# Down weights of the experts by pieces of 512 output columns and two row tiles

## Chip, cores, metric

The kernel runs on one NeuronCore of a Trainium2 chip. The metric is the device time of one execution in microseconds (us); the runs' median is compared. TensorE multiplies, VectorE and ScalarE work elementwise, GpSimd (POOL) and SyncE (SP) mostly issue transfers here. Sixteen DMA engines move data between HBM and the on-chip memory; the sums of TensorE stand in eight banks of 512 fp32 columns.

## What is computed

One step of a decoder trunk of two layers on 320 tokens (256 of a prompt, 64 of samples), model width 1024. Each layer has a mixer (gated MLP and a linear recurrence) and a channel mixer: a dense SwiGLU in layer 0, in layer 1 the best two of eight expert SwiGLUs, with hidden width 2816. The part that the change touches is this (`h` is the normed input, `combine` the gate of each token for each expert):

```python
def swiglu(h, w_gate, w_up, w_down):
    return (jax.nn.silu(h @ w_gate) * (h @ w_up)) @ w_down

def moe_swiglu(h, router_w, w_gate, w_up, w_down):
    ...
    out = jnp.zeros_like(h)
    for e in range(N_EXPERTS):
        out = out + combine[..., e:e + 1] * swiglu(h, w_gate[e], w_up[e], w_down[e])
    return out
```

## The kernel before

All weights are read in fp32 and each product is made of three: weights and inputs are split into a high part (fp32r) and a low part, and high x high, high x low and low x high are summed. Weights come in chunks of 2048 columns per partition, each in two pieces of 1024 columns (512 KB). A piece `p` lands in slot `p % RING` of `raw` (RING = 6); ScalarE copies it to `whi` (`high_of`, L940), VectorE subtracts to get `wlo` (`low_of`, L1430), and TensorE multiplies. SP issues piece `p` when VectorE is done with piece `p - 6` (L531); ScalarE waits for the landing and for TensorE to be done with piece `p - 6`.

The first half of the run is layer 0 and the mixer of layer 1. Then come the eight experts, one after the other, the first seven as a loop (`item` is the expert's number, `ahead` is true), the last one unrolled. At most 128 token rows are taken per expert. An expert has 33 chunks in the list `ECH`: for each of six column groups (five of 512 columns and one of 256) gate and up, and then eleven `down` chunks. A gate or up piece of a 512-column group holds two row tiles (of 128 rows) of 512 columns each. A down chunk holds row tiles 2j and 2j+1 with all 1024 output columns, and each of its two pieces is one row tile.

TensorE's product of a gate or up piece is six matmuls of 512 columns into one bank (L1907 to L1909), four pieces to a bank. For a down piece (L1896 to L1898) it is three matmuls into bank 6 (output columns 0 to 511) and three into bank 7 (512 to 1023), over all 22 row tiles. The stationary operand is the hidden rows `heh` and `hel` (high and low), 128 x 128 for each row tile. Every four row tiles TensorE waits for the hidden rows' low part (`hel_ready`). After each piece it raises `pe_mark`; `MB` is its count before the experts, so that 2 * NEC = 66 marks make one expert.

Each engine has its own order, written out by hand with three chunks of lead (AHEAD = 3): in `chunk(i)` ScalarE and VectorE first split pieces of chunk i + 3 and then do what belongs to chunk i. ScalarE: the silu (L954), the hidden rows' high part (L933), the next expert's input (L928), and behind the last chunk the expert's output, scaled by the gate. For the first seven experts that is `expert_out` (L984), which POOL then scatters to the sum of rows; for the last one it is `last_out_high` (L978), from which VectorE makes `last_out_low` (L1438), TensorE brings the rows back to token order (L1931, L1932), and VectorE sums (L1445). Before the change `half_down`, raised at the last matmul into bank 6, lets the first half of L978 start; L984 waits for the last `pe_mark`. VectorE: the hidden product (L1458), the hidden rows' low part (L1422), the next expert's input (L1415).

Of the kernel before, what the change touches and what calls it, by code (L numbers as in the profile page):

```python
# [5 lines left out]
def hybrid_trunk_program(nc, A, OUT):  # L6
# [32 lines left out]
    KF = FF // 128  # L39
# [17 lines left out]
    RING = 2 * AHEAD  # L57
# [354 lines left out]
    xrow_in = sem("expert_rows_in")  # L412
    y_ready = sem("expert_out_ready")
    y_added = sem("expert_out_added")
    half_down = sem("expert_out_first_half_psum")
    pickt_psum = sem("pick_turned_psum")
    pickt_ready = sem("pick_turned_ready")
    yl_ready = sem("last_out_low_ready")
# [90 lines left out]
    @block.sync  # L509
    def _(sp):  # L510
        sp.dma_start(xt[:, 0:PAIRS, :], A["x_prompt"][0].rearrange("(t p) d -> p t d", p=128)).then_inc(x_in[0], 16)
        sp.dma_start(xt[0:64, PAIRS, :], A["x_sample"].rearrange("b j d -> (b j) d")).then_inc(x_in[1], 16)
        for n, (name, k) in enumerate((("norm_mix_g", KD), ("norm_ffn_g", KD), ("lower_bounds", H), ("hgrn_norm_g", H))):
            r = (P_MIX, P_FFN, P_LB, P_HG)[n]
            sp.dma_start(prow[r:r + LAYERS * k, :], A[name].rearrange("l (k p) -> (l k) p", p=128)).then_inc(rows_in, 16)

        for c, (src, kt, cols) in enumerate(chunks):
            for half in range(2):
                p = 2 * c + half
                ks = slice(half * (kt // 2), (half + 1) * (kt // 2))  # L520
                if p >= RING:
                    sp.wait_ge(low_done, p - RING + 1)
                sp.dma_start(raw[:, p % RING, 0:kt // 2 * cols].rearrange("p (k n) -> p k n", n=cols),
                             src[:, ks]).then_inc(raw_full[p % RING], 16)

        def load_expert(item, e):
            for i, (kind, j, part, k0, kt, c0, cols) in enumerate(ECH):
                for half in range(2):
                    p = 2 * i + half
                    sp.wait_ge(low_done, 2 * NEC * item + (2 * NDENSE + p - RING + 1))  # L530
                    sp.dma_start(raw[:, p % RING, 0:kt // 2 * cols].rearrange("p (k n) -> p k n", n=cols),  # L531
                                 rows(A["moe_w_" + kind][0, e], k0 + half * (kt // 2), kt // 2, c0, cols)).then_inc(
                                     raw_full[p % RING], 16)

        with sp.Fori(0, NE) as e:
            load_expert(e, e)
        extra_blocks(sp, lambda item, n: load_expert(item, n % NE))
        for n, t in enumerate(ENDS):
            sp.wait_ge(fout_ready, n + 1)
            if t < PAIRS:  # L540
                sp.dma_start(OUT["y_prompt"][0, 128 * t:128 * t + 128, :], acc[:, t, :]).then_inc(y_out, 16)
            else:
                sp.dma_start(OUT["y_sample"].rearrange("b j d -> (b j) d"), acc[0:64, t, :]).then_inc(y_out, 16)
        sp.wait_ge(y_out, 16 * NT)
# [148 lines left out]
    def _(act):  # L693
# [248 lines left out]
        def chunk(item, i, last, ahead):  # L942

            if i + AHEAD < last:
                high_of(item, i + AHEAD, 0)
            kind, j, cols = ECH[i][0], ECH[i][1], ECH[i][6]
            closed = i == closing.get((kind, j))
            if kind == "gate" and closed:
                act.wait_ge(pe_mark, 2 * NEC * item + (MB + 2 * i + 2))
                if j >= 2:  # L950
                    act.wait_ge(he_ready, NG * item + (j - 1))
                if j == 0:
                    act.wait_ge(rnow_ready, item + 1)
                fn(sge[:, j % 2, 0:cols], bank[2 * (j % 2)][:, 0:cols], ACT.Silu, scale=rnow[:, 0:1]).then_inc(  # L954
                    gate_emptied, 1)
            if i + AHEAD < last:
                high_of(item, i + AHEAD, 1)
            if kind == "up" and closed:
                if j:
                    hidden_high(item, j - 1)  # L960
            if kind == "down" and j == LAST_TURN:
                hidden_high(item, NG - 1)
            if kind == "down" and j == ROWS_TURN and ahead:
                expert_in_high(item + 1)
            if kind == "down" and j == PICK_AT and not ahead:
                nc.scalar.preload_act_table(ACT.Sqrt)
                if not isinstance(item, int):
                    act.wait_ge(back_psum, NO * item - NO * (NE - 1))
                act.wait_ge(pickt_psum, item - (NE - 2))
                fn(pick_t[:], bank[0][:, 0:T], ACT.Copy).then_inc(pickt_ready, 1)  # L970
            if i == NEC - 1 and not ahead:
                act.wait_ge(kept, item + 1)
                for hh in range(2):
                    if hh == 0:
                        act.wait_ge(half_down, item + 1)
                    else:
                        act.wait_ge(pe_mark, 2 * NEC * item + (MB + 2 * NEC))
                    fn(yh[:, 512 * hh:512 * hh + 512], bank[DOWN_BANK + hh][:], ACT.Copy, scale=gate_s[:, 0:1]).then_inc(  # L978
                        y_ready, 1)
            if i == NEC - 1 and ahead:  # L980
                act.wait_ge(pe_mark, 2 * NEC * item + (MB + 2 * NEC))
                act.wait_ge(kept, item + 1)
                for hh in range(2):
                    fn(Y[:, 512 * hh:512 * hh + 512], bank[DOWN_BANK + hh][:], ACT.Copy, scale=gate_s[:, 0:1]).then_inc(  # L984
                        y_ready, 1)

# [549 lines left out]
    def _(pe):  # L1536
# [340 lines left out]
        def chunk(item, i, ahead):  # L1877
# [6 lines left out]
            for half in range(2):  # L1884
                p = 2 * i + half
                pe.wait_ge(low_done, 2 * NEC * item + (2 * NDENSE + p + 1))
                if kind != "down" and part == 0 and half == 0 and j > 1:
                    pe.wait_ge(gate_emptied if kind == "gate" else he_ready, NG * item + (j - 1))
                for q in range(kt // 2):
                    kk = k0 + half * (kt // 2) + q  # L1890
                    if kind == "down":
                        if kk % 4 == 0:
                            pe.wait_ge(hel_ready, NG * item + (kk // 4 + 1))
                        for hh in range(2):
                            w = slice(q * cols + 512 * hh, q * cols + 512 * hh + 512)
                            mm(bank[DOWN_BANK + hh][:], heh[:, kk, :], whi[:, p % RING, w], start=kk == 0, stop=False)  # L1896
                            mm(bank[DOWN_BANK + hh][:], heh[:, kk, :], wlo[:, p % RING, w], start=False, stop=False)  # L1897
                            ins = mm(bank[DOWN_BANK + hh][:], hel[:, kk, :], whi[:, p % RING, w], start=False,  # L1898
                                     stop=kk == KF - 1)
                            if kk == KF - 1 and hh == 0:  # L1900
                                ins.then_inc(half_down, 1)
                    else:
                        if j == 0 and kk % 4 == 0:
                            pe.wait_ge(xg_low, 2 * item + (kk // 4 + 1))
# [82 lines left out]
```

## Time and profile before

| | |
|---|---|
| median of 3 runs | 1604.89 us (1603.32 to 1611.89) |
| profiled execution, its own time | 1610.68 us |
| its span (first to last instruction) | 1608.8 us |
| TensorE busy | 1577.7 us, 98%, 8952 matmuls |
| VectorE busy | 1170.0 us, 73% |
| ScalarE busy | 1008.5 us, 63% |
| VectorE, low part of expert weights (L1430) | 522 x 1220 ns = 620.0 us |
| ScalarE, high part of expert weights (L940) | 522 x 1060 ns = 548.8 us |
| DMA, mean over the span | 248 GB/s |
| DMA, expert stage | 362 to 382 GB/s in slices of 40 us |

How to read it: busy shares are means over stages that have different limits. The DMA rate tells the stages apart: about 105 to 155 GB/s in most slices of the first half, more than twice that among the experts. Matmuls overlap in the profile (their ends are modelled), so the pace of TensorE is read from the starts of its weight loads, of which every matmul has one. L12 is line 12 of the kernel.

### The profile page before, as it was taken

How to read it: one execution, taken by the hardware profiler on the slowest of the kernel's cores; microseconds unless marked ns; L12 is line 12 of the kernel's file. 1: busy time of each engine (PE TensorE's matmuls, PEld its weight loads, DVE VectorE, ACT ScalarE, POOL GpSimd, SP SyncE). 2: the span in 40 equal slices, each digit the busy share in tenths (PEclk: the TensorE clock that was granted, in tenths of full speed). 3: DMA queues.
4: the chain of work that ended last, by engine and by line, in shares of the span. 5: the costliest groups of instructions: out<-in, count | busy, mean ns of one | idle time of the engine just before them, and what ended most of it. 6: DMA issues, size and time to landing. Idle time of an engine off the chain costs nothing.

```text
span 1608.8 us, 25618 instructions
## 1 busy us (share of the span) xinstructions
PE 1577.7 (98%) x8952; PEld 1400.3 (87%) x8953; DVE 1170.0 (73%) x1493; ACT 1008.5 (63%) x1193; POOL 93.1 (6%) x104
## 2 busy tenths in 40 slices
PE   8999999999999999999999999999999999999997
PEld 8899999999999979989988888888888888888785
DVE  6577437544444578733768989898998989899797
ACT  5763235444433576323467888888888788887685
POOL 3000210000000000120010000000000001000000
PEclk9999989999999999998999999999999999999999
DMA  7344444455444433443479999999999999999995
GB/s 238 124 127 140 145 138 122 130 155 146 149 144 152 131 105 119 141 143 106 132 244 367 366 374 374 367 377 367 382 372 366 373 370 379 371 369 370 374 362 200
DMA packets 223102, 398.57 MB, mean 248 GB/s; under 512 B 12368, under 2 KB 103552, under 8 KB 223024
## 3 DMA queue, kind: packets, MB, share of 16 engines
q1 hardware_dynamic: 215920, 372.84, 66.8%
q0 software_dynamic: 6752, 24.02, 4.9%
q8 instruction: 51, 0.84, 0.2%
q10 hardware_dynamic: 352, 0.66, 0.1%
q14 instruction: 27, 0.22, 0.0%
HBM read 383.84 MB, written 13.63 MB: 247 GB/s over the span
## 4 chain that ended last, share of the span: by engine, by line
PE 74%; DVE 8%; DMA 6%; ACT 6%; issue 5%; DVEq 0%; ACTq 0%; POOL 0%; SPq 0%; POOLq 0%
PE bank L1562 10%; PE bank L1564 10%; PE bank L1563 10%; PE bank L1907 7%; PE bank L1909 7%; PE bank L1908 7%; DMA weights_raw<-in_moe_w_up 3%; DVE weights_low L1430 3%; PE bank L1896 3%; PE bank L1898 3%; PE bank L1897 3%; DMA weights_raw<-in_moe_w_down 3%; ACT weights_high L940 2%; PE bank L1748 2%; ACT weights_high L709 1%
## 5 line engine op out<-in xcount | busy, mean ns | idle before, releaser
L1430 DVE TENSOR_TENSOR weights_low<-weights_raw,weights_high 128x1024 fp32r<-128x1024 f32 x522 | 620.0, 1220 | 78.9 <-ACT weights_high L940 69.0
L940 ACT ACTIVATE weights_high<-weights_raw 128x1024 fp32r<-128x1024 f32 x522 | 548.8, 1060 | 141.2 <-DMA weights_raw<-in_moe_w_up 54.5
L1026 DVE TENSOR_TENSOR weights_low<-weights_raw,weights_high 128x1024 fp32r<-128x1024 f32 (+1 forms) x186 | 224.4, 1212 | 286.0 <-ACT weights_high L709 285.8
L709 ACT ACTIVATE weights_high<-weights_raw 128x1024 fp32r<-128x1024 f32 (+1 forms) x186 | 193.5, 1045 | 247.7 <-PE bank L1564 239.4
L1562 PE MATMUL bank<-moving_high,weights_high 128*128 128x320 f32 x944 | 300.2, 318 | 0.7 <-DVE moving_low L1100 0.7
L1563 PE MATMUL bank<-moving_low,weights_high 128*128 128x320 f32 x944 | 296.1, 314 | 0.0
L1564 PE MATMUL bank<-moving_high,weights_low 128*128 128x320 f32 x944 | 296.0, 314 | 0.0
L1907 PE MATMUL bank<-weights_high,expert_in_high 128*128 128x512 f32 (+1 forms) x768 | 290.2, 378 | 4.1 <-DVE weights_low L1430 3.3
L1909 PE MATMUL bank<-weights_high,expert_in_low 128*128 128x512 f32 (+1 forms) x768 | 285.9, 372 | 0.0
L1908 PE MATMUL bank<-weights_low,expert_in_high 128*128 128x512 f32 (+1 forms) x768 | 285.7, 372 | 0.0
L1562 PEld LDWEIGHTS bank<-moving_high,weights_high 128*128 128x128 f32 x944 | 181.6, 192 | 4.0 <-DVE moving_low L1100 1.6
L1563 PEld LDWEIGHTS bank<-moving_low,weights_high 128*128 128x128 f32 x944 | 181.5, 192 | 0.0
L1564 PEld LDWEIGHTS bank<-moving_high,weights_low 128*128 128x128 f32 x944 | 181.2, 192 | 0.0
L1907 PEld LDWEIGHTS bank<-weights_high,expert_in_high 128*128 128x128 f32 x768 | 144.7, 188 | 33.6 <-DVE weights_low L1430 9.0
L1909 PEld LDWEIGHTS bank<-weights_high,expert_in_low 128*128 128x128 f32 x768 | 144.6, 188 | 25.6
L1908 PEld LDWEIGHTS bank<-weights_low,expert_in_high 128*128 128x128 f32 x768 | 144.8, 189 | 24.0
L1896 PE MATMUL bank<-weights_high,expert_hidden_high 128*128 128x512 f32 x352 | 141.0, 401 | 0.0
L1898 PE MATMUL bank<-weights_high,expert_hidden_low 128*128 128x512 f32 x352 | 139.1, 395 | 0.0
L1897 PE MATMUL bank<-weights_low,expert_hidden_high 128*128 128x512 f32 x352 | 138.9, 395 | 0.0
L1898 PEld LDWEIGHTS bank<-weights_high,expert_hidden_low 128*128 128x128 f32 x352 | 66.2, 188 | 15.7
L1897 PEld LDWEIGHTS bank<-weights_low,expert_hidden_high 128*128 128x128 f32 x352 | 66.3, 188 | 14.7
L1896 PEld LDWEIGHTS bank<-weights_high,expert_hidden_high 128*128 128x128 f32 x352 | 66.2, 188 | 14.7
(327 smaller groups left out, 1833.0 us busy)
## 6 DMA issues: line engine op xcount, KB each, us to landing
weights_raw<-in_moe_w_gate SPq DMA_DIRECT2D x176, 512.0 KB, 5.5
weights_raw<-in_moe_w_up SPq DMA_DIRECT2D x176, 512.0 KB, 5.7
weights_raw<-in_moe_w_down SPq DMA_DIRECT2D x176, 512.0 KB, 5.4
weights_raw<-in_w_in SPq DMA_DIRECT2D x80, 512.0 KB, 3.6
weights_raw<-in_dense_w_gate SPq DMA_DIRECT2D x22, 512.0 KB, 3.8
weights_raw<-in_dense_w_up SPq DMA_DIRECT2D x22, 512.0 KB, 3.8
weights_raw<-in_w_out SPq DMA_DIRECT2D x16, 512.0 KB, 3.4
weights_raw<-in_dense_w_down SPq DMA_DIRECT2D x16, 512.0 KB, 3.4
```

The lines of the kernel that those rows point to most:

```text
L940: fn(whi[:, p % RING, 0:n], raw[:, p % RING, 0:n], ACT.Copy).then_inc(high_done, 1)
L1026: v.tensor_tensor(wlo[:, p % RING, 0:n], raw[:, p % RING, 0:n], whi[:, p % RING, 0:n].bitcast(F), ALU.subtract).then_inc(low_done, 1)
L1430: v.tensor_tensor(wlo[:, p % RING, 0:n], raw[:, p % RING, 0:n], whi[:, p % RING, 0:n].bitcast(F), ALU.subtract).then_inc(low_done, 1)
L1562: mm(b[:, 0:T], whi[:, p % RING, w], mh[:, k0 + k, :], start=first and k == 0, stop=False)
L1563: mm(b[:, 0:T], whi[:, p % RING, w], ml[:, k0 + k, :], start=False, stop=False)
L1564: ins = mm(b[:, 0:T], wlo[:, p % RING, w], mh[:, k0 + k, :], start=False, stop=last and ends)
L1896: mm(bank[DOWN_BANK + hh][:], heh[:, kk, :], whi[:, p % RING, w], start=kk == 0, stop=False)
L1897: mm(bank[DOWN_BANK + hh][:], heh[:, kk, :], wlo[:, p % RING, w], start=False, stop=False)
L1898: ins = mm(bank[DOWN_BANK + hh][:], hel[:, kk, :], whi[:, p % RING, w], start=False, stop=kk == KF - 1)
L1907: mm(b[:, 0:cols], xeh[:, kk, :], whi[:, p % RING, w], start=kk == 0, stop=False)
L1908: mm(b[:, 0:cols], xeh[:, kk, :], wlo[:, p % RING, w], start=False, stop=False)
L1909: ins = mm(b[:, 0:cols], xel[:, kk, :], whi[:, p % RING, w], start=False, stop=kk == KD - 1)
```

## The change

A down chunk still holds row tiles 2j and 2j+1, but its pieces are now cut by output columns: the first piece holds both row tiles with columns 0 to 511, the second both with columns 512 to 1023. SP's source changes accordingly (2 KB runs in place of 4 KB). TensorE does six matmuls into bank 6 for the first piece and six into bank 7 for the second, and waits for the hidden rows with the first piece alone. `half_down` goes: the mark after the last but one piece (MB + 2 * NEC - 1) tells that bank 6 is complete, and ScalarE waits for each half's own mark, in all experts.

```diff
-    half_down = sem("expert_out_first_half_psum")
@@ load_expert (SP)
-                    sp.dma_start(raw[:, p % RING, 0:kt // 2 * cols].rearrange("p (k n) -> p k n", n=cols),
-                                 rows(A["moe_w_" + kind][0, e], k0 + half * (kt // 2), kt // 2, c0, cols)).then_inc(
-                                     raw_full[p % RING], 16)
+                    if kind == "down":
+                        src = rows(A["moe_w_down"][0, e], k0, kt, half * cols // 2, cols // 2)
+                    else:
+                        src = rows(A["moe_w_" + kind][0, e], k0 + half * (kt // 2), kt // 2, c0, cols)
+                    sp.dma_start(raw[:, p % RING, 0:kt // 2 * cols].rearrange("p (k n) -> p k n", n=src.shape[2]),
+                                 src).then_inc(raw_full[p % RING], 16)
@@ chunk (ScalarE)
             if i == NEC - 1 and not ahead:
                 act.wait_ge(kept, item + 1)
                 for hh in range(2):
-                    if hh == 0:
-                        act.wait_ge(half_down, item + 1)
-                    else:
-                        act.wait_ge(pe_mark, 2 * NEC * item + (MB + 2 * NEC))
+                    act.wait_ge(pe_mark, 2 * NEC * item + (MB + 2 * NEC - 1 + hh))
...
             if i == NEC - 1 and ahead:
-                act.wait_ge(pe_mark, 2 * NEC * item + (MB + 2 * NEC))
                 act.wait_ge(kept, item + 1)
                 for hh in range(2):
+                    act.wait_ge(pe_mark, 2 * NEC * item + (MB + 2 * NEC - 1 + hh))
...
@@ chunk (TensorE)
-                for q in range(kt // 2):
-                    kk = k0 + half * (kt // 2) + q
+                for q in range(kt if kind == "down" else kt // 2):
+                    kk = k0 + q if kind == "down" else k0 + half * (kt // 2) + q
                     if kind == "down":
-                        if kk % 4 == 0:
+                        if half == 0 and kk % 4 == 0:
                             pe.wait_ge(hel_ready, NG * item + (kk // 4 + 1))
-                        for hh in range(2):
-                            w = slice(q * cols + 512 * hh, q * cols + 512 * hh + 512)
-                            mm(bank[DOWN_BANK + hh][:], heh[:, kk, :], whi[:, p % RING, w], start=kk == 0, stop=False)
-                            mm(bank[DOWN_BANK + hh][:], heh[:, kk, :], wlo[:, p % RING, w], start=False, stop=False)
-                            ins = mm(bank[DOWN_BANK + hh][:], hel[:, kk, :], whi[:, p % RING, w], start=False,
-                                     stop=kk == KF - 1)
-                            if kk == KF - 1 and hh == 0:
-                                ins.then_inc(half_down, 1)
+                        w = slice(512 * q, 512 * q + 512)
+                        mm(bank[DOWN_BANK + half][:], heh[:, kk, :], whi[:, p % RING, w], start=kk == 0, stop=False)
+                        mm(bank[DOWN_BANK + half][:], heh[:, kk, :], wlo[:, p % RING, w], start=False, stop=False)
+                        ins = mm(bank[DOWN_BANK + half][:], hel[:, kk, :], whi[:, p % RING, w], start=False,
+                                 stop=kk == KF - 1)
```

## Rows read from the trace of the kernel before

**Rows 1.** Busy time in one stretch of 100 us: us, engines, granted clock, DMA, GB/s
```profile
1100.00:1200.00 100.00, 100.00 (x478) 83.30 (x477) 91.30 (x93) 82.48 (x88) 5.57 (x2) 1.00 1.03 373
```

**Rows 2.** Waits, 800 us to the end: waiting line, awaited; us, times, longest
```profile
PE bank L1907 <- DVE weights_low L1430: 3.3, 5, 1.3
PEld bank L1907 <- DVE weights_low L1430: 9.0, 13, 1.7
ACT weights_high L940 <- DMA weights_raw<-in_moe_w_down: 37.9, 97, 1.5
ACT weights_high L940 <- PE bank L1909: 6.0, 17, 0.7
```

**Rows 3.** Timeline behind an expert's end: start us, us, engine, line [idle before]
```profile
1019.58 1.25 ACT L984 ACTIVATE expert_out<-bank,gate_of_slot_out 128x512 f32<-128x512 f32 x2
...
1029.36 0.19 PEld L1907 LDWEIGHTS bank<-weights_high,expert_in_high 128*128 128x128 f32 x1 [0.74 <-DVE weights_low L1430]
```

**Rows 4.** Timeline of ScalarE, up pieces, then down pieces of the last expert
```profile
1203.65 1.06 ACT L940 ACTIVATE weights_high<-weights_raw 128x1024 fp32r<-128x1024 f32 x1 [0.21 <-DMA weights_raw<-in_moe_w_gate]
...
1209.08 1.06 ACT L940 ACTIVATE weights_high<-weights_raw 128x1024 fp32r<-128x1024 f32 x1 [0.30 <-DMA weights_raw<-in_moe_w_up]
...
1577.11 1.06 ACT L940 ACTIVATE weights_high<-weights_raw 128x1024 fp32r<-128x1024 f32 x1 [0.20 <-DMA weights_raw<-in_moe_w_down]
...
1582.11 1.06 ACT L940 ACTIVATE weights_high<-weights_raw 128x1024 fp32r<-128x1024 f32 x1 [0.17 <-DMA weights_raw<-in_moe_w_down]
```

**Rows 5.** Timeline of ScalarE in one expert's down stage, its longest idle times
```profile
1182.53 1.06 ACT L940 ACTIVATE weights_high<-weights_raw 128x1024 fp32r<-128x1024 f32 x1 [1.19 <-DMA weights_raw<-in_moe_w_down]
1184.42 1.06 ACT L940 ACTIVATE weights_high<-weights_raw 128x1024 fp32r<-128x1024 f32 x1 [0.83 <-DMA weights_raw<-in_moe_w_down]
...
1199.46 1.07 ACT L940 ACTIVATE weights_high<-weights_raw 128x1024 fp32r<-128x1024 f32 x1 [0.97 <-DMA weights_raw<-in_moe_w_down]
```

**Rows 6.** Issues on SP: line, operation, count, ns min/median/max, first and last start
```profile
L531 SPq DMA_DIRECT2D weights_raw<-in_moe_w_gate x176: 372/373/674, 766.0 to 1547.2; - x176
...
L531 SPq DMA_DIRECT2D weights_raw<-in_moe_w_down x176: 332/333/719, 877.7 to 1582.1; - x176
```

**Rows 7.** DMA issues: transfer, queue, count, KB each, median us to landing
```profile
weights_raw<-in_dense_w_gate SPq DMA_DIRECT2D x22, 512.0 KB, 3.8
...
weights_raw<-in_w_branch_b SPq DMA_DIRECT2D x8, 512.0 KB, 3.5
```

**Rows 8.** Timeline of TensorE's weight loads, gate and up pieces, then down
```profile
1124.89 0.19 PEld L1907 LDWEIGHTS bank<-weights_high,expert_in_high 128*128 128x128 f32 x1
...
1133.05 0.19 PEld L1907 LDWEIGHTS bank<-weights_high,expert_in_high 128*128 128x128 f32 x1
...
1189.62 0.19 PEld L1896 LDWEIGHTS bank<-weights_high,expert_hidden_high 128*128 128x128 f32 x1
...
1206.42 0.19 PEld L1896 LDWEIGHTS bank<-weights_high,expert_hidden_high 128*128 128x128 f32 x1
```

**Rows 9.** Timeline of TensorE's weight loads, row products of the first layer
```profile
57.47 0.19 PEld L1601 LDWEIGHTS bank<-weights_high,moving_high 128*128 128x128 f32 x1
...
65.69 0.19 PEld L1601 LDWEIGHTS bank<-weights_high,moving_high 128*128 128x128 f32 x1
```

**Rows 10.** Weight loads' waits, 1018 to 1111 us and 1204 to 1297 us
```profile
PEld bank L1907 <- DVE weights_low L1430: 1.3, 2, 0.7
...
PEld bank L1907 <- DVE weights_low L1430: 0.5, 1, 0.5
```

**Rows 11.** Timeline of the end: TensorE, ScalarE, VectorE
```profile
1592.73 0.39 PE L1898 MATMUL bank<-weights_high,expert_hidden_low 128*128 128x512 f32 x1
...
1593.22 1.33 ACT L978 ACTIVATE last_out_high<-bank,gate_of_slot_out 128x512 fp32r<-128x512 f32 x2 [3.94 <-PE bank L1898]
...
1593.94 1.41 DVE L1438 SCALAR_TENSOR_TENSOR last_out_low<-bank,gate_of_slot_out,last_out_high 128x512 fp32r<-128x512 f32 x2 [3.40 <-ACT last_out_high L978]
1595.64 0.69 DVE L1445 TENSOR_TENSOR sum_rows<-sum_rows,bank 128x512 f32<-128x512 f32 x1 [0.29 <-PE bank L1932]
```

## Prediction, made blind

> **What bounds the kernel now.** The change touches only the experts, so their stage is read alone. The table of stretches of 100 us gives, for one stretch of it, TensorE 100.00 us busy, VectorE 91.30, ScalarE 82.48 and the DMA engines 1.03, at a granted clock of 1.00, the 2.4 GHz level [rows 1]: four resources nearly full at once. A busy TensorE is no proof that it is the bound, so the next view is the list of waits. From 800 us to the end TensorE's matmuls and weight loads wait for a split weight only 3.3 and 9.0 us, all of it in gate and up pieces (L1907); no wait of a down matmul is in the list. ScalarE, which does the first half of the split, waits 37.9 us for down pieces to land, but only 6.0 us for TensorE's gate and up products to free a slot [rows 2]. So two chains run side by side: TensorE, with nearly no gap, and the feeder, which is transfer, ScalarE's high part and VectorE's low part through rings of six slots. TensorE rarely stands still because the feeder is a little ahead, not far ahead.
>
> Where is the feeder weakest? Once per expert, behind the last down piece, ScalarE evicts the expert's output (1.25 us, then loads a table); ten us later TensorE's weight load idles 0.74 us for VectorE [rows 3]. There a feeder that comes late would be paid for.
>
> **The transfers.** Before, a down piece is one row tile, 128 rows of 4 KB; after, two row tiles of 2 KB each, the shape of a gate piece. Bytes (512 KB), pieces (22 per expert, 176 in all), slots and their order stay. In stretches where ScalarE starts each piece as it lands, its starts give the price of a landing: gate and up, 1203.65 to 1209.08, four gaps, 5.43 / 4 = 1.36 us; down, 1577.11 to 1582.11, four gaps, 5.00 / 4 = 1.25 us [rows 4]. The shape after is the first one, so a down piece lands up to 0.11 us later behind its predecessor: 22 x 0.11 = 2.4 us per expert, 8 x 2.4 = 19 us if every piece were limited by landing and every us reached TensorE. That is the upper bound.
>
> How much is hidden? In a down stage landings at the engines' own pace come in runs of 4 to 8, and between the runs ScalarE stands idle for a piece whose slot came free late, because VectorE was held up by the hidden rows (L1422, L1458) or the next expert's rows (L1415). In the down stage from 1170 to 1203 us the three largest such gaps are 1.19, 0.83 and 0.97 us, against 0.18 us or so within a run [rows 4, 5]. So 2.99 - 3 x 0.18 = 2.4 us of the stage are spare in the transfers, as much as the change takes. A run of 8 grows by at most 8 x 0.11 = 0.9 us and then meets a gap of that size. I leave 0.1 us per expert exposed, +0.8 us in all, with bounds 0 and +19.
>
> SP's issue of a down piece takes 333 ns now, that of a gate piece 373 [rows 6]; SP stands waiting for a slot between issues, so the 40 ns cost nothing. Without that cover they would be 176 x 0.04 = 7 us.
>
> Is a read of half rows worse than gate's? The weights of branch b come in pieces of exactly the new shape (two row tiles, 512 columns out of rows of 1024): 3.5 us to landing, beside 3.8 for the dense gate weights [rows 7]. No penalty, at least while the engines are not full.
>
> The Trainium skill bears on this in "DMA: Bandwidth & Descriptors", section "Why small descriptors are slow (HBM only)": each packet carries a fixed overhead of about three cycles of the transfer engine. The rule speaks against the change, which doubles the packets: 128 more per piece, 8 on each of 16 engines, are (an estimate from that page's 850 MHz) 8 x 3 / 850 MHz = 0.03 us per piece, 5 us over 176 pieces if all of it is exposed. The rows show up to 0.11 us, so the trace asks more than the rule; by the page the upper bound would be +5, and the sum the same.
>
> **TensorE's pace.** Gate and up: from 1124.89 to 1133.05, six pieces of six matmuls, 8.16 / 6 = 1.360 us. Down: from 1189.62 to 1206.42, twelve pieces, 16.80 / 12 = 1.400 us [rows 8]. Count and shape are alike; what differs is that down alternates two banks every three matmuls, and that its stationary operand lies elsewhere. After the change a piece stays in one bank for six. The nearest row is the row product (L1601), also 512 columns and six matmuls to a bank: from 57.47 to 65.69, six groups, 8.22 / 6 = 1.370 us [rows 9]. So a down piece may take 1.37 us if alternation is the cause and 1.40 if not; bounds 0 and -0.04. I take -0.03, by the row product: 22 x 0.03 = 0.66 us per expert, 5.3 us in 8.
>
> Little of it can be kept. TensorE comes to the next gate stage 0.66 us earlier, the feeder does not, and the wait of [rows 3] grows by what was gained. Five of the first seven experts have such waits, between 0.5 and 1.3 us [rows 10]; there the gain is 0. In the two without a wait I keep 0.2 us each (an estimate: TensorE waits 0.5 us in the smallest of the others, so a feeder that is just in time cannot be far ahead). In the last expert no next gate stage follows, and 0.5 us is kept. Sum -0.9, bounds 0 and -7.0.
>
> **The waits that move.** For experts 0 to 6 ScalarE's one wait for the end of down becomes two. It reaches them behind a split (L940) that itself waits for the same last mark, so the first eviction can't come earlier and nothing is gained. One more wait with its register step is dispatched; queued behind it are the two evictions, the table load and the next split, for which VectorE waits. Bounds 0 and 0.1 us each; I take 0.05, +0.3 for seven. TensorE's wait for hidden rows stays at the same chunks (rows 2j and 2j+1 lie in one group of four) and costs nothing.
>
> **The tail.** In the last expert bank 6 is complete three matmuls ahead of the end, after the change six. Its last matmul starts at 1592.73; then come ScalarE's copies from 1593.22, VectorE's low parts from 1593.94 (two in 1.41 us), and the first sum at 1595.64 [rows 11]. Three matmuls more are 0.7 us, but VectorE does the second low part ahead of the first sum, and that one hangs on bank 7, which is complete no earlier: 1593.94 + 1.41 = 1595.35, only 0.29 us before the first sum now. So -0.3 us, bounds 0 and -0.7.
>
> **Sum.** +0.8 - 0.9 + 0.3 - 0.3 = -0.1 us against the profiled execution of 1610.68 us (span 1608.8 and 1.9 around it). The median of the runs is 1604.89; the profiled execution stands 5.8 us above it, within the spread of the runs. Predicted: 1604.8 us.
>
> **The rivals.** One: the landing is exposed, slower. If the gaps of [rows 5] come from the transfers themselves and not from late slots, they don't shrink, the lead over the next expert's first pieces is eaten and TensorE waits as in [rows 3]. It decides once a down stage's landings lose more than the 2.4 us to spare. For it: DMA engines at 1.03, and ScalarE waits for landings in down as well [rows 1, 2]. Against it: a landing of 1.36 us is still shorter than TensorE's 1.40 for a down piece. Price, at 0.085 us a piece (midway between 0.06 and 0.11): 15 us, 1620.
>
> Two: the gain in pace is kept whole. If the feeder follows TensorE through the slots for which ScalarE waits 6.0 us [rows 2], all of 5.3 + 0.3 comes off: 1599. Against it: the 37.9 us of waits for landings beside those 6.0.
>
> Three: nothing of the pace changes, since bank alternation is not why down takes 1.40. The small costs stay: +0.8 + 0.3 - 0.3 = +0.8, 1605.7.
>
> Four: half rows are worse under load than [rows 7] show without it. At twice the difference, 0.22 us a piece, the stage loses 4.8 us, 2.4 more than it has to spare: 8 x 2.4 = +19, 1624.
>
> **How the numbers follow.** Forecast 0.66, its own range 1601 to 1609 (runs of one kernel spread by 8.6 us); one 0.13; two 0.10; three 0.08; four 0.03. The range of 8 in 10 goes from rival two's 1599 to 1613, where half of rival one's price is paid. A measurement of this kernel can tell about 0.5%, 8 us. Slower by more (above 1613): 0.10 of rival one, 0.03 of four, 0.02 of the forecast, 0.15. Faster by more (below 1597): 0.04 of rival two, 0.01 of the forecast, 0.05. Within: 0.80.
>
> **What would show it.** In the profile after: ScalarE's starts in down runs 1.33 to 1.37 us apart; its idle gaps there smaller by some 2 us per expert; down pieces on TensorE at 1.36 to 1.38 us; the waits of L1907 for VectorE grown by up to 0.7 us per expert; the first sum at the end 0.3 us nearer to the last down matmul. The prediction is wrong if TensorE's waits grow by over 1 us per expert, if waits appear at down matmuls, or if the expert stage shortens by what TensorE gained.

## The result, and the profile after

The changed kernel takes 1613.23 us (median; 1607.82 to 1620.38) against 1607.32 us for the kernel before on the same chips (1603.32 to 1612.83). The ratio is 1.0039, with a 95% interval of 1.0027 to 1.0050: 5.9 us slower, where no change was forecast. Against the predicted 1604.8 that is 8.4 us, of which 2.4 lie in the kernel before, whose median over more executions is 1607.3 and not 1604.9. The profiled execution of after took 1620.12 us (span 1618.2), 7 us above its median; that of before lies 3 us above its own. So single profiles tell where time goes, and the medians how much: of the 9.4 us between the two spans 1.5 lie ahead of the experts, whose first weight load starts at 825.4 us before and 826.9 after, where the change does nothing.

Where it went shows in the experts. Taking the first weight load of each expert as its start, TensorE spends 95.08 us in the first expert before and 95.05 after: its own work has not changed. The next six take 95.81 us on average before and 96.98 after, and the whole difference lies in the gate and up stage; the down stage is 31.73 us in each of these seven experts of both profiles. In the last expert gate and up take 66.65 us before and 68.12 after.

Busy time by stretch, as in [rows 1] (TensorE, its weight loads, VectorE, ScalarE, GpSimd, granted clock, DMA, GB/s), after:

```profile
1000.00:1100.00 100.00, 99.17 (x470) 81.61 (x469) 89.17 (x91) 81.07 (x86) 5.57 (x2) 1.00 1.03 366
1100.00:1200.00 100.00, 97.62 (x464) 80.35 (x463) 89.09 (x93) 81.35 (x89) 5.57 (x2) 1.00 1.03 364
```

The clock stays at the 2.4 GHz level, the DMA share at 1.03, and the same share moves a little less: in the six stretches of 100 us from 900 us on, 364 to 371 GB/s where before has 369 to 374. The list of waits from 800 us to the end, after (waiting line, awaited; us, times, longest), beside [rows 2]:

```profile
ACT weights_high L942 <- DMA weights_raw<-in_moe_w_down: 45.4, 115, 1.9
PEld bank L1903 <- DVE weights_low L1429: 16.9, 22, 2.2
ACT weights_high L942 <- PE bank L1905: 8.2, 18, 2.7
PE bank L1903 <- DVE weights_low L1429: 8.2, 12, 1.8
```

TensorE's waits in gate and up (L1903 here) went from 3.3 to 8.2 us, those of its weight loads from 9.0 to 16.9 (two views of the same pauses, not to be added). No down matmul is in the list, although only down was changed: the loss is paid one stage later. ScalarE's waits for down pieces went from 37.9 to 45.4 us.

A landing, from ScalarE's starts in one down stage of after:

```profile
1189.62 1.06 ACT L942 ACTIVATE weights_high<-weights_raw 128x1024 fp32r<-128x1024 f32 x1 [1.11 <-DMA weights_raw<-in_moe_w_down]
...
1192.86 1.06 ACT L942 ACTIVATE weights_high<-weights_raw 128x1024 fp32r<-128x1024 f32 x1 [0.66 <-DMA weights_raw<-in_moe_w_down]
...
1196.90 1.06 ACT L942 ACTIVATE weights_high<-weights_raw 128x1024 fp32r<-128x1024 f32 x1 [0.27 <-DMA weights_raw<-in_moe_w_down]
...
1207.28 1.06 ACT L942 ACTIVATE weights_high<-weights_raw 128x1024 fp32r<-128x1024 f32 x1 [1.29 <-DMA weights_raw<-in_moe_w_down]
```

1192.86 to 1196.90 are three gaps of 4.04 / 3 = 1.35 us, where [rows 4] gave 1.25. Over all down pieces the median distance of one landing from the one before is 1.28 us before and 1.35 after. The long idle times are still there (1.11, 0.66, 1.29), where the forecast had them filled up.

What this does to TensorE is seen where an expert begins (its head, the first pieces of gate and up). The lead there is how far the feeder is ahead: the time from the start of a piece's split on ScalarE to its first use by TensorE. ScalarE, VectorE and TensorE (weight loads) at the head of the fourth expert of after:

```profile
1112.79 1.06 ACT L942 ACTIVATE weights_high<-weights_raw 128x1024 fp32r<-128x1024 f32 x1 [0.40 <-DMA weights_raw<-in_moe_w_gate]
...
1119.56 1.06 ACT L942 ACTIVATE weights_high<-weights_raw 128x1024 fp32r<-128x1024 f32 x1 [0.30 <-DMA weights_raw<-in_moe_w_up]
1120.53 1.25 ACT L983 ACTIVATE expert_out<-bank,gate_of_slot_out 128x512 f32<-128x512 f32 x2
1121.79 1.28 ACT L942 ACT_TABLE_LOAD   x1
1123.09 2.95 ACT L942 ACTIVATE weights_high<-weights_raw 128x1024 fp32r<-128x1024 f32 x3
1126.06 1.28 ACT L956 ACT_TABLE_LOAD   x1
```
```profile
1113.88 3.94 DVE L1429 TENSOR_TENSOR weights_low<-weights_raw,weights_high 128x1024 fp32r<-128x1024 f32 x3 [0.24 <-ACT weights_high L942]
```
```profile
1115.42 0.19 PEld L1903 LDWEIGHTS bank<-weights_high,expert_in_high 128*128 128x128 f32 x1
...
1125.46 0.19 PEld L1903 LDWEIGHTS bank<-weights_high,expert_in_high 128*128 128x128 f32 x1 [1.88 <-DVE weights_low L1429]
...
1130.30 0.19 PEld L1903 LDWEIGHTS bank<-weights_high,expert_in_high 128*128 128x128 f32 x1 [0.89 <-DVE weights_low L1429]
```

The first gate piece is split from 1112.79, its low part is ready at 1113.88 + 1.22 = 1115.10, and TensorE takes it at 1115.42: the feeder has 0.32 us to spare. Six pieces on, ScalarE evicts the expert's output and loads a table; the split that would have begun at 1119.56 + 1.35 = 1120.91 begins at 1123.09, 2.18 us late. 2.18 - 0.32 = 1.86, and TensorE's weight load idles 1.88. The second table load costs the next 0.89. This is the smallest lead of that profile. In the kernel before the same pause meets a larger one; ScalarE and TensorE at the head of its fifth expert, the second largest there:

```profile
1202.37 1.06 ACT L940 ACTIVATE weights_high<-weights_raw 128x1024 fp32r<-128x1024 f32 x1 [0.24 <-DMA weights_raw<-in_moe_w_gate]
```
```profile
1207.82 0.19 PEld L1907 LDWEIGHTS bank<-weights_high,expert_in_high 128*128 128x128 f32 x1
```

5.45 us from split to use, less the 2.3 that both parts take, are 3.1 us to spare, more than the pause. On average over experts 1 to 6 (the first is number 0) the lead is 4.97 us before and 3.82 after.

### The profile page after: what moved, and what is told of

Its sections match the earlier page's. It is cut to its first block, busy times and chain, and to the rows that moved or that the text cites. A ratio compares the mean times of both kernels' runs of the same rounds, so it can differ in the third digit from the quotient of the medians.

```text
span 1618.2 us, 25618 instructions
## 1 busy us (share of the span) xinstructions
PE 1584.8 (98%) x8952; PEld 1403.2 (87%) x8953; DVE 1172.9 (72%) x1493; ACT 1010.2 (62%) x1193; POOL 90.9 (6%) x104
## 4 chain that ended last, share of the span: by engine, by line
PE 68%; DVE 10%; DMA 9%; ACT 7%; issue 6%; DVEq 0%; ACTq 0%; POOL 0%; SPq 0%; POOLq 0%
PE bank L1561 10%; PE bank L1562 10%; PE bank L1563 10%; PE bank L1903 6%; PE bank L1905 5%; PE bank L1904 5%; DVE weights_low L1429 5%; DMA weights_raw<-in_moe_w_up 4%; DMA weights_raw<-in_moe_w_down 3%; PE bank L1894 3%; PE bank L1896 3%; PE bank L1895 3%; ACT weights_high L942 2%; PE bank L1747 2%; ACT weights_high L711 1%
## 5 line engine op out<-in xcount | busy, mean ns | idle before, releaser
L1903 PE MATMUL bank<-weights_high,expert_in_high 128*128 128x512 f32 (+1 forms) x768 | 291.6, 380 | 8.8 <-DVE weights_low L1429 8.2
L1903 PEld LDWEIGHTS bank<-weights_high,expert_in_high 128*128 128x128 f32 x768 | 145.0, 189 | 41.5 <-DVE weights_low L1429 16.9
L1894 PE MATMUL bank<-weights_high,expert_hidden_high 128*128 128x512 f32 x352 | 140.9, 400 | 0.0
L1894 PEld LDWEIGHTS bank<-weights_high,expert_hidden_high 128*128 128x128 f32 x352 | 66.2, 188 | 14.8
```

Source lines behind the costliest of these rows:

```text
L1894: mm(bank[DOWN_BANK + half][:], heh[:, kk, :], whi[:, p % RING, w], start=kk == 0, stop=False)
L1903: mm(b[:, 0:cols], xeh[:, kk, :], whi[:, p % RING, w], start=kk == 0, stop=False)
```

## The experiments

### Which part of the change costs

**transfers_alone** is the kernel before with only the new reads:

```diff
+                    if kind == "down":
+                        src = rows(A["moe_w_down"][0, e], k0, kt, half * cols // 2, cols // 2)
+                    else:
+                        src = rows(A["moe_w_" + kind][0, e], k0 + half * (kt // 2), kt // 2, c0, cols)
...
```

> The kernel before with the transfers of the change alone: a down piece is read as two row tiles of 512 columns, TensorE multiplies in its old order and ScalarE keeps its one wait, so the down products are formed from other columns than the reference's. Theory L (half rows land later; the feeder's lead over the next expert's gate stage shrinks; TensorE waits there): the whole loss, about +6 us, 1613, and the waits of TensorE's gate and up weight loads for VectorE rise from 9.0 towards 17 us. Rival O (the loss comes from the rest: TensorE's new order and ScalarE's second wait): 1607, within 1.5 us of the kernel before.

Measured: 1.0036 (1.0023 to 1.0049), 1613.43 us. **all_but_transfers** is its counterpart, the changed kernel with the old reads for all pieces.

> The changed kernel with the old transfers (one row tile of 1024 columns per piece), everything else changed; the down products are formed from other rows than the reference's. Theory L: the time of the kernel before, 1607, within 1.5 us, and TensorE's waits for VectorE in gate and up as before (9 us of weight loads). Rival O: 1613, as the changed kernel.

Measured: 0.9992 (0.9978 to 1.0006), 1608.18 us. The waits, first of transfers_alone, then of all_but_transfers:

```profile
PEld bank L1910 <- DVE weights_low L1433: 12.9, 19, 2.3
```
```profile
PEld bank L1900 <- DVE weights_low L1426: 5.8, 13, 1.2
```

The loss is in the transfers alone. TensorE's new order and ScalarE's second wait together cost nothing that can be measured. The lead of a single profile is a rough guide, though: it is 5.07 us in transfers_alone, no less than before, although its time has the whole loss. Over three profiles with half rows (after, transfers_alone, banks_swapped below) it is 4.38 us on average, over three with full rows (before, all_but_transfers, hidden_rows_lower below) 5.14. **quarter_rows** raises the dose in the changed kernel: `rows(..., min(k0, KF - 4), 4, half * cols // 4, cols // 4)`, rows of 1 KB.

> The changed kernel with down pieces read as four row tiles of 256 columns, rows of 1 KB, the same bytes; the products are not the reference's. Theory L: if 128 packets more cost 0.09 us of a landing, 256 more cost 0.18, a landing takes about 1.5 us, the down stage has nothing to spare any more, and from a third to all of 22 x 0.18 = 4 us per expert is paid: 1624 to 1645, with waits of TensorE at down pieces too. Rival O: as the changed kernel, 1613.

Measured: 1.0111 (1.0090 to 1.0133), 1626.04 us. ScalarE's starts in a down stage, and the waits:

```profile
1198.55 1.06 ACT L942 ACTIVATE weights_high<-weights_raw 128x1024 fp32r<-128x1024 f32 x1 [0.44 <-DMA weights_raw<-in_moe_w_down]
...
1204.55 1.06 ACT L942 ACTIVATE weights_high<-weights_raw 128x1024 fp32r<-128x1024 f32 x1 [0.42 <-DMA weights_raw<-in_moe_w_down]
```
```profile
PEld bank L1903 <- DVE weights_low L1429: 23.7, 25, 1.9
...
PEld bank L1894 <- DVE weights_low L1429: 1.1, 1, 1.1
```

Four gaps, 6.00 / 4 = 1.50 us, against TensorE's 1.40. The lead at the head falls to 3.16 us, and one wait at a down matmul (L1894) appears. Time follows the landing: 1.28, 1.35, 1.51 us (medians) go with 0, +5.9 and +17.9 us (four executions).

### Why a down piece takes TensorE 1.40 us

After the change it still does (median 1.396 before and after). **banks_swapped** exchanges banks 0 and 1 with 6 and 7: `bank = bank[6:8] + bank[2:6] + bank[0:2]`.

> The changed kernel with banks 0 and 1 exchanged for 6 and 7 everywhere, so that down accumulates in physical banks 0 and 1 and every second gate and up group in 6 and 7. If the bank's place is why a down piece takes TensorE 1.40 us where a gate piece takes 1.36, down goes to 1.36 and half of the gate and up groups to 1.40; if the place of the stationary operand (or anything else of the down stage) is why, down stays at 1.40 and gate and up at 1.36. Time either way as the changed kernel, 1613, within 4 us.

Measured: down 1.396, gate and up 1.360 whichever bank they fill; 1616.49 us in one execution. So it is neither the alternation nor the bank. The place of the stationary operand was next. **expert_rows_at_top** puts gate's and up's operand at the upper end of a partition, **hidden_rows_lower** moves down's operand 35 KB lower, to byte 158720. The edit of the first:

```diff
-xeh = later("expert_in_high", [128, KD, CAP], R, xh_at)
-xel = later("expert_in_low", [128, KD, CAP], R, xl_at)
+xeh = later("expert_in_high", [128, KD, CAP], R, o)
+xel = later("expert_in_low", [128, KD, CAP], R, o + 4 * KD * CAP)
```

> The kernel before with the expert's input rows (TensorE's stationary operand in gate and up) moved from byte 110720 and 120960 of a partition to 217088 and 221184, above the hidden rows. If the place of the stationary operand sets the pace, a gate or up piece takes 1.40 us in place of 1.36, the gate and up stage becomes 44 x 0.036 = 1.6 us longer per expert, up to +12 us in all; if not, 1.36 and no change.

> The kernel before with the hidden rows' high and low parts (TensorE's stationary operand in down) placed at byte 158720 and 169984 of a partition in place of 194560 and 205824. If their place is why a down piece takes 1.40 us, it takes 1.36 and the down stage of each expert 22 x 0.036 = 0.8 us less; of 6 us at most one third is kept, since the feeder then is the bound: 1605 to 1607. If the place is not why: 1.40 and no change, within 1.5 us.

Weight loads of gate in expert_rows_at_top, the first and the eleventh L1907 in a row, ten times three matmuls apart:

```profile
1124.08 0.19 PEld L1907 LDWEIGHTS bank<-weights_high,expert_in_high 128*128 128x128 f32 x1
...
1131.05 0.19 PEld L1907 LDWEIGHTS bank<-weights_high,expert_in_high 128*128 128x128 f32 x1
```

6.97 / 5 = 1.39 us a piece where it was 1.36: the place sets the pace. hidden_rows_lower left down at 1.396 and the time at 1.0006 (0.9989 to 1.0023), so 158720 is still on the slow side. **hidden_rows_below_before** (and **_after**, the same on the changed kernel) puts down's operand into the space of the dead residual, bytes 90240 to 112768, and moves some neighbours, gate's high part by 2 KB. Its two main lines:

```diff
+heh = later("expert_hidden_high", [128, KF, CAP], R, m_at - 4 * KD * T)
+hel = later("expert_hidden_low", [128, KF, CAP], R, m_at - 4 * KD * T + 4 * KF * CAP)
```

> The kernel before with the hidden rows (stationary in down) at byte 90240 to 112768 of a partition, in place of 194560 to 217088; expert_rows and expert_out take a place above. If stationary operands below some place between 125056 and 158720 are loaded faster, a down piece takes TensorE 1.36 us in place of 1.396, the down stage is 0.8 us shorter per expert; theory R: but the feeder then wins back only 22 x (1.36 - 1.27) = 2.0 us there in place of 2.8, so most of the gain comes back as waits in gate and up: 1602 to 1607. If the place is not why: no change.

> The changed kernel with the same placement. Theory R: down at 1.36 us against landings of 1.35 wins nothing back, and neither does gate or up, so every delay of the feeder is paid by TensorE: the price of the change rises from 6 us to 8 to 13 us above hidden_rows_below_before, about 1614. Rival T: the price stays 6 us, about 1610.

Down weight loads of hidden_rows_below_before, 22 times three matmuls apart:

```profile
1191.56 0.19 PEld L1898 LDWEIGHTS bank<-weights_high,expert_hidden_high 128*128 128x128 f32 x1
...
1206.52 0.19 PEld L1898 LDWEIGHTS bank<-weights_high,expert_hidden_high 128*128 128x128 f32 x1
```

14.96 / 11 = 1.36. The down stage is 31.0 us instead of 31.73, yet the time is 1.0002 (0.9985 to 1.0020): the 0.7 us per expert came back as waits in gate and up, which take 65.1 us on average in experts 1 to 6 where before took 64.1. After: 1.0027 (1.0012 to 1.0042). Theory R of these expectations says that the feeder wins a lost lead back wherever TensorE is slower than the landings; its rival T, that the landing of down pieces alone sets the loss. The price of the change is 0.25% here, 4 us, and with both intervals 0.3 to 7.7 us: below the 8 to 13 that R asked for, though narrowly.

The mirror of this, TensorE slower in gate and up, with and without the change:

> The kernel before with the expert's input rows at byte 217088 and up, the kernel of expert_rows_at_top, timed this time. Theory R (TensorE's pace in a stage against the pace of landings there decides whether the feeder can win back a lost lead; the change takes the winning back in down away): every gate and up piece takes TensorE 1.396 us against landings of 1.35, so lead is won back all along and TensorE has no waits: 8 x 96.33 us in the experts, 1608 to 1611. Rival T (the loss hangs on the landing of down pieces alone, whatever the pace elsewhere) says the same of this kernel; it is the base for the next.

> The changed kernel with the expert's input rows at byte 217088 and up. Theory R: with gate and up at 1.396 us a piece TensorE gives the feeder 44 x 0.04 = 1.8 us per expert to win back, more than the 0.7 us that the half rows cost, so the change costs nothing: the time of expert_rows_at_top_timed within 1.5 us, about 1610, and TensorE's waits for VectorE in gate and up near 0. Rival T: 6 us more than expert_rows_at_top_timed, 1616.

Measured: 1.0031 (1.0018 to 1.0045) and 1.0055 (1.0034 to 1.0076). The price is 0.24%, 3.9 us, between R's 0 and T's 6 us, and with both intervals 0 to 7.9 us: it doesn't part them. In the profile without the change the experts take 96.33 us each and none of experts 1 to 6 waits for a split; with it three of them do, two at the seventh and tenth piece, where ScalarE pauses. Theory R is not borne out by the first placement, and this one leaves it open.

### What the smaller lead runs into

ScalarE loads two tables per expert because each turn of its loop starts with none assumed. **one_table_load_before** and **_after** add `nc.scalar.preload_act_table(ACT.Silu)` at the loop's head.

> The kernel before with ScalarE's table for SiLU loaded at the head of the expert loop, so that the second table load of each expert (1.28 us, between the third and fourth split of the gate stage) is not needed. Theory L (the feeder's lead at the head of the gate stage pays for late landings): the lead grows by up to 1.28 us, TensorE's waits in gate and up of some 0.7 us per expert mostly vanish, -3 to -5 us, about 1604. Rival T (the transfers themselves are the limit there and hide the table load): no change, within 1.5 us of the kernel before.

> The changed kernel with the same edit. Theory L: the price of the half rows is paid out of the regained lead: about 1.5 us of waits per expert fall to some 0.5, -6 to -8 us against the changed kernel, and the distance to the kernel before with the same edit is 2 to 3 us in place of 6. Rival T: no change, 1613, the distance stays 6 us.

Measured: 0.9991 (0.9976 to 1.0006) and 1.0022 (1.0004 to 1.0041). Less than half of the expected gains, and a price of still 0.31%. ScalarE loads one table per expert there instead of two. **no_table_load_before** and **_after** write the loop out, `for e in range(NE - 1):` in place of `act.Fori`, so that neither load is needed behind the first expert.

> The kernel before with ScalarE's expert loop written out, so that neither table load of an expert is needed behind the first (2 x 1.28 us per expert less in front of the gate stage's splits). Theory H (waits arise at ScalarE's pause): TensorE's waits at the seventh, tenth and thirteenth gate or up piece vanish in experts 1 to 6, -2 to -4 us, about 1604. Theory T: no change, within 1.5 us.

> The changed kernel with the same edit. Theory H: the pause is 1.3 us in place of 3.9, less than the lead of 1.5 to 2 us that the half rows leave, so the price of the change falls to 1 or 2 us above no_table_load_before (what remains is the last expert's), about 1606. Theory T: the price stays 4 to 6 us, about 1609 to 1612.

Measured: 0.9983 (0.9971 to 0.9995) and 1.0015 (1.0000 to 1.0030). The kernel before gains 2.7 us (0.8 to 4.7), but the price stays at 0.32%, 5 us. Theory H, that ScalarE's pause is where it is paid, falls in this form. ScalarE, GpSimd and TensorE in no_table_load_after show where the waits went:

```profile
1020.50 1.25 ACT L983 ACTIVATE expert_out<-bank,gate_of_slot_out 128x512 f32<-128x512 f32 x2
1021.63 2.95 ACT L942 ACTIVATE weights_high<-weights_raw 128x1024 fp32r<-128x1024 f32 x3
...
1032.25 1.06 ACT L942 ACTIVATE weights_high<-weights_raw 128x1024 fp32r<-128x1024 f32 x1 [3.84 <-DMA weights_raw<-in_moe_w_up]
```
```profile
1022.52 1.58 POOL L674 DMA_INDIRECT sum_rows_kept<-expert_out,row_of_slot_out  x1 [57.22 <-ACT expert_out L983]
```
```profile
1034.62 0.19 PEld L1903 LDWEIGHTS bank<-weights_high,expert_in_high 128*128 128x128 f32 x1 [1.94 <-DVE weights_low L1429]
```

No table is loaded, but once the output is evicted GpSimd scatters it into the kept sums, and from 6 us behind that ScalarE stands 3.84 us for a weight piece. The DMA view of before, 1020 to 1036 us in slices of 0.4 us, around its scatter of 1021.60:

```profile
GB/s 394 369 399 399 374 384 384 394 369 394 399 394 358 297 282 179 215 225 225 251 358 394 410 410 410 410 410 399 374 358 399 410 369 379 384 394 358 379 394 389
```

From 1025.2 to 1028.0 the core moves 179 to 297 GB/s, and most of that is the scatter itself (q0; the weights are q1). Packets, MB and share of time of the two from 1026 to 1028 us, before:

```profile
q0 software_dynamic: 95, 0.34, 85.0%
q1 hardware_dynamic: 51, 0.10, 15.2%
```

The weights move 0.10 MB in 2 us, 50 GB/s, where they have some 385 ahead of it. Three weight pieces stand issued all this while, so it is not for want of issues. Each of the seven scatters of before and of after shows the same; by an estimate from the packets' bytes, each takes 2.4 to 2.6 us of transfer time from the weights. So a second disturbance stood behind the first, as large as ScalarE's pause. The last pair takes it away as well: **no_scatter_before** and **_after** are the two kernels without table loads, with a copy of one row in the scatter's place; the outputs of experts 0 to 6 are then missing from the sums.

```diff
-scatter_add()
+pool.dma_start(SUM[T + CAP - 1:T + CAP], Y[CAP - 1:CAP, :]).then_inc(y_added, 16)
```

> no_table_load_before with the scatter that adds an expert's output to the kept sums (512 KB read and written in memory, experts 0 to 6) replaced by a copy of one row, so those experts' parts are missing from the sums. Theory B (the lead at the head of an expert is spent by fixed disturbances; without them no wait is left): experts 1 to 6 at 95.1 to 95.3 us, the waits at the thirteenth and twenty-third pieces gone, -2 to -4 us against no_table_load_before, about 1602. Theory T: no gain but in the transfers themselves, 1604 to 1606.

> The same of the changed kernel. Theory B: a lead that is smaller by 0.6 to 1.2 us is still larger than what is left to disturb it, so experts 1 to 6 take 95.1 to 95.3 us here too and the price of the change falls to 0 to 2 us (the last expert's alone), about 1603. Theory T: the price stays at 5 us, about 1608.

Measured: 0.9968 (0.9954 to 0.9982) and 0.9960 (0.9942 to 0.9978). The price is gone: the changed kernel is 1.0 us below the other by the medians, and both intervals together leave at most 2.4 us of it. The waits from 800 us on, first of no_scatter_before, then of no_scatter_after:

```profile
ACT weights_high L940 <- PE bank L1898: 37.1, 114, 0.6
ACT weights_high L940 <- PE bank L1909: 31.5, 88, 2.0
...
PEld bank L1907 <- DVE weights_low L1430: 2.0, 3, 0.9
```
```profile
PEld bank L1903 <- DVE weights_low L1429: 2.2, 4, 0.8
```

In both, experts 1 to 6 take 95.21 us each, and what is left of TensorE's waits lies in the last expert. The landings are as late as ever (1.35 us in down after, 1.28 before); the lead at the head is still smaller after, 5.53 us against 6.18; but what is left at the head, ScalarE's 1.25 us for the output, is smaller than what the feeder has to spare, 1.6 us in the worst of experts 1 to 6. In no_scatter_before ScalarE now waits for slots that TensorE frees (37.1 us in down, and 31.5 in gate and up, where [rows 2] has 6.0): the feeder follows TensorE. Taking the scatter away removes both its stop of the weight transfers and its own traffic; the pair does not part these two. Nor was the scatter taken away alone: removing the table loads left the price where it was (0.31 and 0.32% for 0.39), so the scatter may be all that it needs.

### A kernel faster than both

**all_three_before** and **_after** write ScalarE's loop out, place down's operand as in hidden_rows_below, and spread the last expert's reads of the kept sums over it by a wait of GpSimd ahead of each.

> The kernel before with three edits: the expert loop written out on ScalarE, the hidden rows below byte 112768 (a down piece takes TensorE 1.36 us), and the last expert's three reads of the kept sums spread over its pieces 28, 38 and 50 in place of one burst. Theory H: experts 1 to 6 come to 94.5 to 95 us in place of 95.8, and the last expert loses up to 3 us of waits: -8 to -12 us, about 1597. Theory T: DMA stays the bound, and only the last expert's part is gained: about 1604.

> The changed kernel with the same three edits. Theory H: with down at 1.36 us and landings of 1.35 the lead is refilled nowhere, and the price is back: 4 to 8 us above all_three_before, about 1603. Theory T: 4 to 6 us above it. The price tells nothing between the two here; the sum tells whether the gain of the three edits holds with half rows as well.

Measured: 0.9975 (0.9961 to 0.9989), 1605.64 us, and 1.0037 (1.0022 to 1.0052). The first is faster than both kernels, as no_table_load_before is with one line changed, and the two can't be told apart; -8 to -12 us did not come. The spread reads gained nothing: the last expert's gate and up stage takes 66.5 us as before, and its down stage 32.1 us up to the last piece where it took 30.0. The price of the change is 0.62% here by the ratios, 10 us (6.7 to 13.3 with both intervals), and 8 us by the medians. The intervals reach into that of the change itself (4.3 to 8.0 us), so it is not shown to be larger than elsewhere. The single profiles (95.39 and 95.73 us for each of experts 1 to 6) show only 2 us of it, which stays open.

## Why the prediction was wrong

**The transfers: the landing sized well, the hiding wrong.** The step that failed is "How much is hidden?". Of the 6 us between the forecast change and the measured one, some 5 are its term, and 0.9 the gain in pace below. It took the three long idle times of [rows 5] for time to spare, 2.4 us per expert, and left 0.1 us exposed. The landing was sized well: 0.07 us more a piece over all, 0.10 in single rows, where 0.11 was the bound. But idle time of ScalarE in the down stage wasn't spare: its waits for down pieces grew from 37.9 to 45.4 us, and the loss was paid at the next head. The reading that fits this: while the feeder is faster than TensorE in down (1.28 against 1.40 us), it wins back the lead that the head of an expert has used up, by an estimate 22 x 0.12 = 2.6 us per stage. At 1.35 it wins 22 x 0.05 = 1.1. Of the 1.5 us between, 1.15 are missing from the lead at the head in these two profiles (4.97 to 3.82), and 0.8 over three of each sort. Paid is 5.9 / 8 = 0.7 us per expert: 0.1 should have been 0.7. That the transfers cost it, and that it is paid behind an expert's end, the runs show; that it goes by the lead won back is an argument from profiles whose leads scatter by as much.

**Rival one** had the path right, down to TensorE's waits behind ScalarE's pause, but it was to decide only above 2.4 us, and then in full (15 us). No such point was seen: the lead is spent at every head on fixed disturbances (the pause of 2.2 us, a second table load, 2.4 us of the weights' transfers for the scatter), so a shortfall of 22 x 0.07 = 1.5 us, well below 2.4, is paid in part. That the price vanishes without them is shown by the no_scatter pair; that it is paid at the pause alone was refuted by the no_table_load pair.

**TensorE's pace.** -0.03 us a piece did not come; rival three's premise was right, bank alternation was not the cause. The row product of [rows 9] was the wrong nearest row: its stationary operand lies low in the partition, as gate's does. What the text said of keeping the gain held: where the pace did fall to 1.36 (hidden_rows_below_before), of 8 x 0.75 = 6 us nothing is found in the time (1.0002, an interval of -2.4 to +3.2 us).

**ScalarE's second wait**: +0.3 forecast; all_but_transfers stands at -1.3 us, within its interval of 0. **SP's issues** of down pieces take 373 ns now; at the end of each of them at least two earlier pieces were still to land, so the 40 ns had the cover that the text gave them.

**The tail** came as forecast. The last down matmul and the first sum, before, then after:

```profile
1593.42 0.40 PE L1898 MATMUL bank<-weights_high,expert_hidden_low 128*128 128x512 f32 x1
```
```profile
1603.32 0.40 PE L1896 MATMUL bank<-weights_high,expert_hidden_low 128*128 128x512 f32 x1
```
```profile
1605.15 1.27 DVE L1444 TENSOR_TENSOR sum_rows<-sum_rows,bank 128x512 f32<-128x512 f32 x2
```

1605.15 - 1603.32 = 1.83 us, and 1595.64 [rows 11] - 1593.42 = 2.22: 0.4 us nearer, 0.3 forecast.

**The rule of the Trainium skill** ("DMA: Bandwidth & Descriptors", section "Why small descriptors are slow (HBM only)", a fixed cost of about three cycles per packet) pointed the right way, and its upper bound of 5 us came nearest to the 5.9 measured, by accident: its 0.03 us per piece is less than half of the 0.07 found, and of 176 x 0.07 = 12 us of later landings only half was paid. 8 packets more on each of 16 engines cost 0.07 us, 16 more (quarter_rows) another 0.16: 9 to 10 ns a packet, if packets are all that differs, where the rule gives an estimated 3.5.

## What to carry to other kernels

When a ring feeds an engine that never stops, ask for the lead at the worst place of the loop, not for idle time at the best: idle time of a feeder that runs ahead can be the lead being rebuilt. Cost a slower transfer by how much less lead it wins back, and look at what the lead is spent on in the next stage. To test such a reading, remove the disturbances one by one: here the price stood when the first was gone and vanished with the second. Read the lead from several profiles, for it scattered by as much as the change took from it.

## What was not expected of the hardware

Six matmuls of 128x512 with their weight loads take 1.360 us while the stationary operand lies below byte 125056 of a partition (90240 to 112768 and 110720 to 125056 were tried) and 1.396 us where it lies from 158720 up (three places), at a granted clock of 1.00 in both. Where between them the border lies, and why, was not tried. The product of [rows 9], whose operand begins at 110720 too, takes 1.370.

An indirect transfer that adds 128 rows of 4 KB to memory nearly stops the weight transfers of the same core for some 2.5 us, beginning 3.4 to 4.1 us after its issue (all seven, before and after): from 1026 to 1028 us they move 0.10 MB of 0.44, and the scatter the rest.
